# A hybrid streaming encoder on eight cores: the ninth dense visit of a prefix pair moved behind the chain's first product

## The chip, the cores and the metric

The kernel runs on the 8 cores of one Trainium2 chip. The time is the device time, in microseconds (us), of the slowest core of one execution; all times below are us unless marked otherwise. Each core has TensorE (PE in the profile, its weight loads are PEld), VectorE (DVE), ScalarE (ACT), GpSimd (POOL) and SyncE (SP, which issues the DMAs here).

## What is computed

One layer of a streaming encoder: RMSNorm, one combined projection, a sliding-window attention branch and an RWKV-7 branch, a gated merge, SwiGLU and a final RMSNorm, for a prompt of 2048 rows and a sample of 32 rows. The part that sets the order of the work is the recurrence of the RWKV-7 branch:

```python
def step(S, inp):
    r_t, w_t, k_t, v_t, kk_t, a_t = inp
    sa = jnp.einsum('bhij,bhj->bhi', S, -kk_t)
    S = (S * w_t[:, :, None, :] + sa[..., None] * (kk_t * a_t)[:, :, None, :]
         + v_t[..., None] * k_t[:, :, None, :])
    return S, jnp.einsum('bhij,bhj->bhi', S, r_t)
```

Here p = RMSNorm(x) @ w_in gives r, k, v and the low-rank inputs, after a token shift. The state S (8 heads of 64 x 64) has to run over all rows in order.

## The kernel before

Each core owns 256 of the prompt's rows, and computes the state ahead of them itself: it runs the recurrence over the 1792 rows before its own (the prefix), in 7 blocks of 256 rows, then over its own rows and the sample. The recurrence goes by pairs of two chunks of 64 rows, so 128 rows in a pair: pairs 0 to 13 are the prefix, two to a block, 14 and 15 are the core's own, 16 is the sample. A float32 product is split into three products of rounded parts: an operand is rounded to hi, and lo is the remainder.

Four kinds of work are laid over each other, so that in one period of the schedule (TP, 11 steps called HOP) one pair of each stage is worked on:

- the dense projection of a block three periods ahead, 9 planes of 128 columns (keys `P`). A plane is 8 contraction tiles of three matmuls. It is done in two halves, called visits: 4 tiles, so 12 matmuls of 128 x 260, all issued from L814. 18 visits make a block, 9 in each of two periods.
- the elementwise work of the next pair (`elementwise`), which begins on TensorE with the lora product za (L890).
- the inverse of the pair's triangular matrix (`inverse`), products of 32 x 32 and 64 x 64 tiles with copies between: it begins with u, lk and kb0 (L868, L831, L839), goes on with tv (L839), and ends with w (L973) and e (L982).
- the chain over the states (`chain`), which for each pair begins with the product xv (L1005) of `lk` and the values, and ends with the state update of the second chunk on VectorE, s1 (L1804) and s2 (L1808).

Every engine gets one instruction stream. The function `run` builds it: each stage is a generator that yields a tag (a number in time), and the stage with the lowest tag issues next. The tags set only the order on an engine; at run time an instruction starts as soon as the semaphore counts that it waits for are reached and the instruction before it is out of the way. So nothing on an engine can pass an instruction that waits.

The visits' tags come from the table `FILL`, one row for each of a block's two periods, in HOPs from the period's start (L230). Block 1 has its own list, so the table holds for blocks 0 and 2 to 6. Odd-numbered and even-numbered visits together make a plane: the first sets `tag`, the second `mid` and `end` (L208, L209). In the first period of a block the ninth visit is the first half of the fifth plane; in the second period it is the second half of the ninth and last plane. After a plane's end ScalarE evicts the bank (L1160, at `end`), and VectorE does the token shift from the same bank (L1531, at `end` + 0.4).

Other tags near a period's end: e stands at 9.0 HOPs, xv at 10.55 (`ct(p, -0.45)`), the next pair's u at 11.0. xv waits for these counts:

```python
pe.wait_ge(iV, I_V.at(p, "vb"))
pe.wait_ge(iA, I_A.at(p, "kb1"))
if p:
    pe.wait_ge(cV, C_V.all(p - 1))
```

The last of them is s2 of the second chunk of the pair before. On VectorE, s1 and s2 have the tag 8.75. The norm of a later block puts three additions of squares (L1518) on VectorE in the first period of a block, tag 8.6. In the second period of a block the next block's input is rounded in two halves, hi on ScalarE (L1148) and lo on VectorE (L1528); the first rounding needs the last plane's first half, the second one (tag 10.45) needs the last plane done. For the own rows (xff, hhf) both need the last plane done. ScalarE copies xv's result (L1294, tag 10.95) and then kb0's (L1259, tag 0.35 of the next period); za waits for the latter. tv waits for VectorE's cut of lk (L1721).

SyncE starts the weight loads of the own stage, and GpSimd its memsets, when the last plane of block 6 is done.

Of the kernel before, what the change touches and what calls it, by code (L numbers as in the profile page):

```python
# [36 lines left out]
NA = NRW + 6  # L37
DOWN = (8, 8, 6)

FILL = ((0.4, 2.4, 3.6, 4.6, 5.8, 6.6, 7.6, 8.6, 9.5), (0.4, 2.4, 3.6, 4.6, 5.8, 6.6, 7.6, 8.6, 9.5))  # L40

FIRST_FILL = tuple(1.4 + 0.53 * i for i in range(2 * PRE_PLANES))
EVEN = tuple(0.35 + 11 / 15 * i for i in range(15))
# [42 lines left out]
def base(p):  # L86
    return 3 * TP + 20.0 + p * TP
# [124 lines left out]
class Plan:  # L212


    def __init__(self):
        tiles = []

        def add(key, tag, n, parts):
            tiles.append(Tile(key, tag, n, parts))
# [7 lines left out]
        for b in range(NBLK):  # L227
            t0 = base(2 * b) - 3 * TP
            add(("ms", b), 0.5 if b == 0 else t0 - TP + (4.32 if b == 2 else 1.0) * HOP, XB, [None])
            tags = iter([t0 + TP * k + HOP * s for k in range(2) for s in FILL[k]] if b != 1 else [base(0) + HOP * s for s in FIRST_FILL])  # L230
            for i in range(PRE_PLANES):
# [1795 lines left out]
```

## Time and profile before

| what | value |
|---|---|
| median of 3 runs | 967.93 |
| lowest and highest of the runs | 967.2 and 987.23 |
| the profiled execution's own time | 969.82 |
| its span on the slowest core (core 0) | 968.0 |
| spans of the eight cores | 956.9 to 968.0 |
| busy share of the span: TensorE, VectorE, ScalarE, GpSimd | 92%, 65%, 54%, 26% |

The profile is of one execution, on the slowest core. Its own time is 1.8 longer than the span, which goes from the first instruction to the last. In the order of time a row gives the start, the length, the engine, the line, the operation, what it writes and reads, and in square brackets the idle time of the engine just before it and who released it. "Issue" stands where the engine waited for nothing that the profile shows. A row with a count merges equal instructions that follow each other.

### The profile page before, as it was taken

How to read it: one execution, taken by the hardware profiler on the slowest of the kernel's cores; microseconds unless marked ns; L12 is line 12 of the kernel's file. 1: busy time of each engine (PE TensorE's matmuls, PEld its weight loads, DVE VectorE, ACT ScalarE, POOL GpSimd, SP SyncE). 2: the span in 40 equal slices, each digit the busy share in tenths (PEclk: the TensorE clock that was granted, in tenths of full speed). 3: DMA queues.
4: the chain of work that ended last, by engine and by line, in shares of the span. 5: the costliest groups of instructions: out<-in, count | busy, mean ns of one | idle time of the engine just before them, and what ended most of it. 6: DMA issues, size and time to landing. Idle time of an engine off the chain costs nothing.

```text
span 968.0 us, 38027 instructions; the slowest of 8 cores (956.9 to 968.0 us)
## 1 busy us (share of the span) xinstructions
PE 887.5 (92%) x17317; PEld 810.0 (84%) x17317; DVE 631.1 (65%) x1143; ACT 522.1 (54%) x935; POOL 256.3 (26%) x248
## 2 busy tenths in 40 slices
PE   1989999999999999989999997978989999999996
PEld 0878888888888888878888886866888899999996
DVE  5675566667675576776666666756478777777443
ACT  5563655655556456654656464645455555554441
POOL 0131212323122312222213231310003155555431
PEclk9989999999999999989999997989899999999999
DMA  8210100101001001022223321111237555656661
GB/s 257 77 46 3 47 4 4 48 3 47 4 4 47 3 3 65 3 92 68 89 89 90 95 61 57 58 33 60 72 121 268 163 175 182 188 176 180 181 181 46
DMA packets 30880, 82.13 MB, mean 85 GB/s; under 512 B 3584, under 2 KB 13696, under 8 KB 30592
## 3 DMA queue, kind: packets, MB, share of 16 engines
q1 hardware_dynamic: 30720, 79.70, 26.7%
q8 instruction: 137, 2.24, 1.0%
q14 instruction: 23, 0.19, 0.1%
HBM read 77.98 MB, written 1.80 MB: 82 GB/s over the span
## 4 chain that ended last, share of the span: by engine, by line
PE 74%; DVE 11%; ACT 9%; issue 4%; DMA 1%; POOL 1%; DVEq 0%; SPq 0%; ACTq 0%
PE PS L814 48%; PE PS L847 4%; PE PS L857 3%; PE PS L839 2%; ACT L1096 2%; PE PS L1035 2%; ACT wh L1119 2%; DVE wl L1504 2%; PE PS L890 2%; PE PS L1043 2%; PE PS L868 1%; PE PS L1024 1%; ACT nn L1204 1%; PE PS L982 1%; PE PS L831 1%
## 5 line engine op out<-in xcount | busy, mean ns | idle before, releaser
L1119 ACT ACTIVATE wh<-raw 128x1024 fp32r<-128x1024 f32 (+1 forms) x120 | 125.2, 1044 | 128.9 <-PE PS L814 123.6
L814 PE MATMUL PS<-hh,pw_hi 128*128 128x260 f32 x504 | 159.4, 316 | 8.3 <-DVE hl L1528 6.1
L814 PE MATMUL PS<-hl,pw_hi 128*128 128x260 f32 x504 | 144.8, 287 | 0.0
L814 PE MATMUL PS<-hh,pw_lo 128*128 128x260 f32 x504 | 144.6, 287 | 0.0
L1504 DVE TENSOR_TENSOR wl<-raw,wh 128x1024 fp32r<-128x1024 f32 (+1 forms) x86 | 108.6, 1265 | 53.2 <-ACT wh L1119 52.7
L814 PEld LDWEIGHTS PS<-hh,pw_hi 128*128 128x128 f32 x504 | 97.5, 193 | 17.2 <-issue 9.7
L814 PE MATMUL PS<-h2h,wh 128*128 128x260 f32 x352 | 100.2, 285 | 2.2 <-DVE h2l L1647 2.2
L814 PEld LDWEIGHTS PS<-hl,pw_hi 128*128 128x128 f32 x504 | 97.6, 194 | 2.9 <-issue 2.9
L814 PE MATMUL PS<-h2l,wh 128*128 128x260 f32 x352 | 99.9, 284 | 0.0
L814 PE MATMUL PS<-h2h,wl 128*128 128x260 f32 x352 | 99.7, 283 | 0.0
L814 PEld LDWEIGHTS PS<-hh,pw_lo 128*128 128x128 f32 x504 | 97.4, 193 | 0.0
L814 PE MATMUL PS<-hhf,wh 128*128 128x260 f32 (+2 forms) x288 | 94.1, 327 | 1.1 <-DVE wl L1504 0.7
L1474 POOL TENSOR_TENSOR wl<-raw,wh 128x1024 fp32r<-128x1024 f32 (+1 forms) x34 | 79.3, 2333 | 58.9 <-ACT wh L1119 58.9
L1466 POOL TENSOR_SCALAR tt<-pair,parity 128x256 f32<-128x256 f32 x34 | 33.4, 993 | 223.0 <-DVE pair L1733 223.0
L814 PE MATMUL PS<-hlf,wh 128*128 128x260 f32 (+2 forms) x288 | 85.2, 296 | 0.0
L814 PE MATMUL PS<-hhf,wl 128*128 128x260 f32 (+2 forms) x288 | 85.2, 296 | 0.0
L1096 ACT ACT_TABLE_LOAD x43 | 55.2, 1283 | 28.0 <-DVE nn L1679 25.5
L814 PEld LDWEIGHTS PS<-h2h,wh 128*128 128x128 f32 x352 | 66.7, 190 | 2.5 <-DVE h2l L1647 2.4
L814 PEld LDWEIGHTS PS<-h2l,wh 128*128 128x128 f32 x352 | 66.7, 190 | 0.1
L814 PEld LDWEIGHTS PS<-h2h,wl 128*128 128x128 f32 x352 | 66.8, 190 | 0.0
L1531 DVE SCALAR_TENSOR_TENSOR rw<-PS,cst,rw 128x256 f32<-128x256 f32 x63 | 30.2, 480 | 49.5 <-ACT rw L1160 49.3
L814 PEld LDWEIGHTS PS<-hhf,wh 128*128 128x128 f32 x288 | 55.6, 193 | 6.0 <-issue 2.0
(248 smaller groups left out, 2201.2 us busy)
## 6 DMA issues: line engine op xcount, KB each, us to landing
raw<-w SPq DMA_DIRECT2D x96, 512.0 KB, 3.7
raw<-w_down SPq DMA_DIRECT2D x16, 512.0 KB, 3.9
xr<-xpre SPq DMA_DIRECT2D x7, 1040.0 KB, 5.7
pw_raw<-w SPq DMA_DIRECT2D x9, 512.0 KB, 14.0
raw<-w_down SPq DMA_DIRECT2D x8, 384.0 KB, 3.9
xff<-xfull SPq DMA_DIRECT2D x1, 1424.0 KB, 8.4
xres<-xfull SPq DMA_DIRECT2D x1, 1040.0 KB, 8.5
y<-xres SPq DMA_DIRECT2D x8, 130.0 KB, 1.9
```

The lines of the kernel that those rows point to most:

```text
L814: mm = pe.matmul(PS[:, b, 0:n], wt, mov[:, kk_, c0:c0 + n], start=starts and a == 0, stop=stops and a == 2)
L839: mm = pe.transpose(PS[:, b, 128 * j:128 * j + 128], planes_(j), mat[:, M_ID])
L847: mm = pe.matmul(PS[quarter(q), b, 32 * h:32 * h + 32], lhs[quarter(q), h, :], rhs_[quarter(q), h, :], start=True, stop=True)
L857: mm = pe.matmul(out[quarter(q), :, h, :], lhs[quarter(q), h, :], pair[quarter(q), :, h, :], start=True, stop=True)
L890: mm = pe.matmul(PS[:, bk, PW * j:PW * j + PW], lora[rows, 0, 128 * j:128 * j + 128], x1s(p, 0, rows), start=True, stop=True)
L1035: mm = pe.matmul(PS[half(1 - c), (B_RHS, B_UP)[h // 4], CH * n:CH * n + CH], tt[i][half(r), s, :], rhs[half(r), s, :], start=True, stop=True)
L1096: act.preload_act_table_set(name)
L1119: act.activation(wh[i][:, 0:n], raw[raw_buf[u]][:, 0:n], ACT.Copy).then_inc(hi_done, 1)
L1466: pool.tensor_scalar(tt[p % 2][:, :, 32 * k:32 * k + 32], s1[:, 0], parity[:, k:k + 1], None, ALU.mult).then_inc(iG, 1)
L1474: pool.tensor_tensor(wl[i][:, 0:n], raw[raw_buf[u]][:, 0:n], wh[i][:, 0:n], ALU.subtract).then_inc(lo_done["G"], 1)
L1504: dve.tensor_tensor(wl[i][:, 0:n], raw[raw_buf[u]][:, 0:n], wh[i][:, 0:n], ALU.subtract).then_inc(lo_done["V"], 1)
L1531: return dve.scalar_tensor_tensor(out=out, in0=prev, scalar=cst[:, C_MU + i:C_MU + i + 1], in1=out, op0=ALU.mult, op1=ALU.add)
```

## The change

The last number of both rows of the table goes from 9.5 to 10.7:

```diff
-FILL = ((0.4, 2.4, 3.6, 4.6, 5.8, 6.6, 7.6, 8.6, 9.5), (0.4, 2.4, 3.6, 4.6, 5.8, 6.6, 7.6, 8.6, 9.5))
+FILL = ((0.4, 2.4, 3.6, 4.6, 5.8, 6.6, 7.6, 8.6, 10.7), (0.4, 2.4, 3.6, 4.6, 5.8, 6.6, 7.6, 8.6, 10.7))
```

TensorE, end of the second period of block 2, before: the ninth visit's last two matmuls (it stands directly behind e, L982), then xv (L1005) and the next pair's u, lk and kb0.

```order
L814 MATMUL PS<-hl,pw_hi 128x260
L814 MATMUL PS<-hh,pw_lo 128x260
L1005 MATMUL PS<-vs_106,lk_100 64x64 x16
L868 MATMUL PS<-at_85,bk_87 32x32 x32
L831 MATMUL PS<-at_85,bk_87 64x64 x16
L839 MATMUL PS<-mat,bk_87 128x128 x4
```

The same place after: e, then xv, and the visit's first three matmuls behind it.

```order
L982 MATMUL PS<-pair_95,pack_91 32x32 x16
L1005 MATMUL PS<-vs_106,lk_100 64x64 x16
L814 MATMUL PS<-hh,pw_hi 128x260
L814 MATMUL PS<-hl,pw_hi 128x260
L814 MATMUL PS<-hh,pw_lo 128x260
```

So xv has moved ahead of the visit's twelve matmuls, and the visit stands between xv and u. The same exchange is made at ten places, the ends of both periods of blocks 2 to 6. In block 0 no such product stands near the visit, and TensorE's order stays.

ScalarE, at the end of the same block: the two roundings (hh), the copy of e (tt), the eviction of the last plane (rw), the table load and tanh of the pair after, the copy of xv (rhs) and of kb0 (kb).

```order
 L1148 ACTIVATE hh<-xr 128x1040
 L1259 ACTIVATE tt_98<-PS 32x8x32
-L1160 ACTIVATE rw_74<-PS,omu 128x256
 L1096 ACT_TABLE_LOAD
 L1204 ACTIVATE rw_74<-rw_74 64x128
 L1148 ACTIVATE hh<-xr 128x1040
 L1294 ACTIVATE rhs<-PS 128x2x2x128
+L1160 ACTIVATE rw_74<-PS,omu 128x256
 L1259 ACTIVATE kb_104<-PS 128x512
```

The eviction has moved from ahead of the table load to behind the copy of xv. It is so at the ends of blocks 2 to 6. At the end of block 0 the eviction moves behind the second rounding.

VectorE, the same place: the copy of e (tt), the two remainders (hl), the token shift from the last plane's bank (rw), and the next pair's two cuts (pack).

```order
 L1787 COPY tt_98<-PS 32x8x32
-L1528 TENSOR_TENSOR hl<-xr,hh 128x1040
-L1531 SCALAR_TENSOR_TENSOR rw_74<-PS,cst,rw_74 128x256
-L1528 TENSOR_TENSOR hl<-xr,hh 128x1040
+L1528 TENSOR_TENSOR hl<-xr,hh 128x1040 x2
+L1531 SCALAR_TENSOR_TENSOR rw_74<-PS,cst,rw_74 128x256
 L1728 TENSOR_TENSOR pack_90<-PS,cmask 128x256
```

The token shift has moved behind the second remainder. At the ends of first periods ScalarE and VectorE keep their order, since the visit there ends no plane. GpSimd's and SyncE's orders stay everywhere.

## Rows read from the trace of the kernel before

**Rows 1.** Table of stretches: length; PE, PEld, DVE, ACT, POOL busy; clock; DMA
```profile
130.00:420.00 290.00, 281.15 (x7724) 249.33 (x7720) 194.94 (x410) 166.20 (x336) 71.96 (x92) 0.99 0.06 20
```

**Rows 2.** Order of time, TensorE, end of block 2's first period
```profile
132.74 0.69 PE L982 MATMUL PS<-pair,pack 32*32 32x32 f32 x32
133.37 0.39 PE L814 MATMUL PS<-hh,pw_hi 128*128 128x260 f32 x1
...
135.01 0.69 PE L1005 MATMUL PS<-vs,lk 64*64 64x64 f32 x32
...
138.98 1.16 PE L890 MATMUL PS<-rw,lora 64*128 64x128 f32 x16
```

**Rows 3.** Order of time, VectorE, the same place
```profile
131.06 2.56 DVE L1518 TENSOR_TENSOR sq<-sq 128x1040 f32<-128x1040 f32 x3
...
134.10 0.43 DVE L1808 TENSOR_TENSOR st<-st,pcol 128x256 f32<-128x256 f32 x1
```

**Rows 4.** Order of time, TensorE and VectorE, first periods of blocks 5 and 6
```profile
319.92 0.69 PE L982 MATMUL PS<-pair,pack 32*32 32x32 f32 x32
...
385.78 0.69 PE L982 MATMUL PS<-pair,pack 32*32 32x32 f32 x32
...
321.16 0.42 DVE L1808 TENSOR_TENSOR st<-st,pcol 128x256 f32<-128x256 f32 x1
...
384.71 0.43 DVE L1808 TENSOR_TENSOR st<-st,pcol 128x256 f32<-128x256 f32 x1
```

**Rows 5.** Order of time, TensorE and VectorE, second periods of blocks 2, 3, 6
```profile
164.69 0.69 PE L982 MATMUL PS<-pair,pack 32*32 32x32 f32 x32
...
226.29 0.69 PE L982 MATMUL PS<-pair,pack 32*32 32x32 f32 x32
...
417.17 0.69 PE L982 MATMUL PS<-pair,pack 32*32 32x32 f32 x32
...
164.77 0.43 DVE L1808 TENSOR_TENSOR st<-st,pcol 128x256 f32<-128x256 f32 x1
...
226.74 0.42 DVE L1808 TENSOR_TENSOR st<-st,pcol 128x256 f32<-128x256 f32 x1
...
417.61 0.42 DVE L1808 TENSOR_TENSOR st<-st,pcol 128x256 f32<-128x256 f32 x1
```

**Rows 6.** Who waited for whom, TensorE, 150 to 420: total, times, longest
```profile
PE PS L839 <- DVE lk L1721: 1.3, 4, 0.3
PE PS L890 <- ACT kb L1259: 0.9, 4, 0.2
```

**Rows 7.** Order of time, ScalarE, end of block 3's second period
```profile
229.16 1.28 ACT L1096 ACT_TABLE_LOAD   x1
...
232.11 0.58 ACT L1259 ACTIVATE kb<-PS 128x512 f32<-128x512 f32 x1
```

**Rows 8.** Order of time, VectorE and TensorE, the same place
```profile
233.58 0.68 DVE L1721 TENSOR_TENSOR lk<-PS,mask 128x512 f32<-128x512 f32 x1
...
234.32 0.66 PE L839 MATMUL PS<-mat,rw 128*128 128x128 f32 x4 [0.33 <-DVE lk L1721]
```

**Rows 9.** Order of time, TensorE, after block 0 and after block 6
```profile
63.53 1.12 PE L839 MATMUL PS<-mat,rw 128*128 128x128 f32 x4 [0.76 <-DVE lk L1721]
...
425.30 2.08 PE L890 MATMUL PS<-rw,lora 64*128 64x128 f32 x16 [2.38 <-ACT kb L1259]
```

**Rows 10.** Stretches around 300 and 326; order of time, TensorE, behind block 5's first period
```profile
300.00:310.00 10.00, 9.01 (x270) 7.60 (x267) 4.24 (x11) 7.05 (x12) 3.99 (x6) 1.00 0.02 3
326.00:328.00 2.00, 2.00 (x22) 1.88 (x17) 1.46 (x4) 0.36 (x1) 0.73 (x1) 0.50 0.00 0
...
322.18 0.69 PE L1005 MATMUL PS<-vs,lk 64*64 64x64 f32 x32
...
325.60 0.91 PE L831 MATMUL PS<-at,bk 64*64 64x64 f32 x19 [1.66 <-issue]
...
329.57 1.16 PE L890 MATMUL PS<-rw,lora 64*128 64x128 f32 x16
```

## Prediction

> **What bounds the kernel now.** I read the table of stretches first, then TensorE's order of time at the ends of the pairs, then what VectorE and ScalarE do at the same moments, then the list of waits. In the prefix TensorE is the bound: of the 290 us between 130 and 420 it is busy 281.15, at a granted clock of 0.99, while VectorE is busy 194.94 and ScalarE 166.20 [rows 1]. So an instruction that only changes its place on TensorE costs and gains nothing by itself. What counts is whether some instruction on TensorE now finds its operand late, or an operand that was late now comes in time. All that follows is about waits of a few tenths to one microsecond, at ten places.
>
> At the end of a pair's period four things stand in a row on TensorE [rows 2]: the inverse's last product (L982) at 132.74, the ninth dense visit from 133.37, the chain's first product (L1005) at 135.01, and then the next pair's products up to the lora product (L890) at 138.98. They follow each other without a gap, so the visit fills 135.01 - 133.37 = 1.64 us between L982 and L1005, and a small product keeps TensorE for 0.63 (133.37 - 132.74).
>
> L1005 waits for several counters, and the one that comes last is VectorE's second state update of the pair before (L1808, the line `C_V.all(p - 1)`). In the first period of a block VectorE does the sum of squares for a later block just ahead of it: 2.56 us from 131.06, and then the state update ends at 134.10 + 0.43 = 134.53 [rows 3]. Today that is 0.48 before L1005 at 135.01, and nobody sees it, because the visit covers it.
>
> **The change part by part.** Nothing is added or removed. Twelve matmuls, ten times (blocks 2 to 6, two periods each), move from ahead of L1005 to behind it. SyncE and GpSimd keep their order, and no DMA is issued elsewhere. ScalarE and VectorE change their order only where the visit ends a plane, that is at the end of each block.
>
> 1. First period of a block, four times: the cover goes. L1005 now wants to start where the visit did. The handover from VectorE to TensorE takes 0.06: the lk cut ends at 233.58 + 0.68 = 234.26 and the product that waited for it starts at 234.32 [rows 8]. So L1005 starts at 134.53 + 0.06 = 134.59 in place of 133.37, and TensorE stands idle 1.22. By the same subtraction the next two give 1.22 and 1.21, and the fourth 321.16 + 0.42 + 0.06 - (319.92 + 0.63) = 1.09 [rows 4]. I sum 1.22 + 1.22 + 1.21 + 1.09 = 4.74. The fifth such place has none: there the state update ends at 384.71 + 0.43 = 385.14, before L982 has begun at 385.78 [rows 4]; the sum of squares for the own rows stands behind it. What is behind L1005 on TensorE waits with it: the visit, and then the whole next pair. Bounds of this term: 0, if the recorded end of VectorE's update is far later than its signal, and 4.74, which I take, since the 0.06 handover leaves little room.
>
> 2. Second period of a block, five times: L1005 becomes nearly late. At 164.69 + 0.63 = 165.32 it wants to start and the update is done at 164.77 + 0.43 + 0.06 = 165.26: no wait. At the next it is 226.74 + 0.42 + 0.06 - (226.29 + 0.63) = 0.30, and the same at the last, 417.61 + 0.42 + 0.06 - (417.17 + 0.63) = 0.29 [rows 5]; the two between them are like these. Three of the five (the last is counted in part 4) make 3 x 0.30 = 0.90.
>
> 3. The same places, what goes. Today TensorE waits there twice: four times 0.2 for ScalarE's kb copy (0.9 together) and four times 0.3 for VectorE's lk cut (1.3 together) [rows 6]. Today ScalarE's eviction of the block's last plane waits for the visit, and behind the eviction stands a table load of 1.28 [rows 7]. After the change the eviction stands behind the chain's copy, so the table load runs while the visit still runs. The visit ends later by 0.63 (L1005 goes first) + 0.30 = 0.93. The kb copy, now at 232.11, therefore comes at least 1.28 - 0.93 = 0.35 sooner, while TensorE comes to its product 0.30 later: 0.65 of relief against a wait of 0.2, so it goes, four times. VectorE's second remainder follows the same rounding on ScalarE, and the lk cut comes behind it, behind one more eviction than today. I take that wait as gone too. Gain: 0.9 + 1.3 = 2.2 (lower bound 0.9, if the lk wait stays).
>
> 4. The last block's end. There both roundings wait for the whole last plane, so the table load stays behind the visit. ScalarE's chain, and with it the kb copy for which TensorE already waits 2.38 at 425.30 [rows 9], moves by the visit's later end, 0.29 + 0.63 = 0.92. The weight loads of the own stage are released by the same visit and move with it. Cost 0.92; the lower bound is 0, if the moved eviction gave all of it back.
>
> 5. Block 0, before the first pair: only ScalarE's and VectorE's order moves, one eviction behind the second rounding. The kb copy can come one eviction later, but the product behind it waits 0.76 for VectorE's lk cut anyway [rows 9], whose queue holds the same work as before. Cost 0.
>
> Sum: 4.74 + 0.90 - 2.2 + 0.92 = 4.36. What is late next, once L1005 waits: nothing that TensorE meets within the period, since ScalarE and VectorE keep their distance to it. TensorE does not catch up, as it is busy 97% of this stretch, and the own stage begins only when the prefix ends.
>
> The profiled execution took 969.82 (span 968.0 and 1.8 around it), so the sum gives 974.18 on its own terms. It lies 1.89 above the median of the runs, 967.93; the same difference on the median gives 972.3, which I predict.
>
> **The clock.** New gaps could also cost clock. After a gap of 1.66 at 325.60 the granted clock was 0.50, the lower of its two levels, 1.2 GHz [rows 10]. From L1005 to L890 that end of a period took 329.57 - 322.18 = 7.39, against 138.98 - 135.01 = 3.97 elsewhere [rows 2, 10]; less the gap, the fall cost 1.76. But in the ten microseconds from 300, in which TensorE was idle 0.99, the clock stayed at 1.00 [rows 10]. The new gaps of 1.09 to 1.22 lie between the two, nearer to 0.99, so my sum takes no fall. The Trainium skill, page TensorE: Matmul & The Clock Gate, section on a second failure mode of the clock (queue depth-cycling), says that short idle times between groups of matmuls, when they come often enough, make the clock swing between its levels. By that rule the four new gaps would each pay, and the time would be that of the second rival below; the trace agrees with it in one row and not in the other.
>
> **The rivals.**
> First, faster: the state update is not in fact what L1005 finds late, as its signal comes well before the recorded end, so that terms 1 and 2 vanish and the gain of term 3 stays. The point from which it decides is the start of L1005 at the end of the first periods: within 0.1 of L982's end. With the visit's end later by 0.63 alone, time: 967.93 - 2.2 + 0.63 = 966.4. For it speaks that both waits in rows 6 are real and stand on the path. Against it, the 0.06 handover and VectorE's fixed order, in which the 2.56 of squares stand ahead of the update.
> Second, slower by more: each of the four new gaps drops the clock once. Time: 972.3 + 4 x 1.76 = 979.3; one fall alone, 974.1. It decides at a gap length between 0.99 and 1.66, and by what falls on the slowest core. Against it, row for row, the stretch from 300.
> Third, no difference: the idle time is made up in the own stage, where TensorE waits for others anyway (2.38 at 425.30). Then about 968 remains. Against it: these waits begin when the prefix ends.
>
> **How the numbers follow.** Chances: my forecast 0.67, the first rival 0.08, the second (with one to four falls) 0.17, the third 0.08. The range goes from the first rival's 966.4, rounded down to 966, to 979.5, just above the second's four falls; the forecast's own range, from the bounds of terms 3 and 4 and half of term 1, is 969 to 974. A measurement of this kernel tells about 2% from no change, some 19 us; all the cases lie within 12. So faster by over 2% 0.01, within 2% 0.97, slower by over 2% 0.02.
>
> **What would show it.** In the changed profile TensorE should stand idle about 1.1 to 1.2 ahead of L1005, released by VectorE's st, at four ends of first periods, 0.2 to 0.3 at four ends of second ones, and not at the fifth first period. The waits of L890 for kb and of L839 for lk should be gone from the ends of blocks 2 to 5, and the wait for kb at the prefix's end should be near 3. If L1005 shows no wait, terms 1 and 2 are wrong; if the two waits stay, term 3; if stretches at 0.50 stand behind the new gaps, the second rival is right.

## The result, and the profile after

The change made the kernel slower, by less than a single measurement tells apart: 974.93 us median against 968.08, a ratio of 1.0079 (interval 1.0054 to 1.0104), which is 5.2 to 10.1 us. A second measurement gave 1.0077 (1.0059 to 1.0095). The forecast was 4.4 us slower. The sign and the main mechanism came out; one of the gains did not, and the size is about 3 us more than forecast. Most of what follows is about those 3 us.

The list of who waited for whom on TensorE, of the changed kernel, from 130 to 430, that is from ahead of the end of block 2's first period to behind the prefix's last L1005 (us in total, times, longest; [rows 6] has the kernel before):

```profile
PE PS L1005 <- DVE st L1808: 6.1, 8, 1.2
PE PS L1035 <- issue: 2.5, 1, 2.5
PE PS L857 <- issue: 2.1, 1, 2.1
PE PS L847 <- DVE pair L1733: 1.8, 5, 0.4
PE PS L847 <- ACT vs L1259: 1.4, 4, 0.3
```

Three things are to be seen. The first row is new: the chain's first product now waits for VectorE's state update, eight times, 6.1 together. The two rows of [rows 6] are gone. And a row is there that the forecast does not have: L847, a few products behind L890, waits four times for ScalarE's copy of the values, 1.4 together. The two rows marked issue are taken up below.

The end of a first period in the order of time, TensorE and then VectorE of the changed kernel, against [rows 2] and [rows 3]:

```profile
135.28 0.69 PE L982 MATMUL PS<-pair,pack 32*32 32x32 f32 x32
137.21 0.69 PE L1005 MATMUL PS<-vs,lk 64*64 64x64 f32 x32 [1.23 <-DVE st L1808]
137.83 0.39 PE L814 MATMUL PS<-hh,pw_hi 128*128 128x260 f32 x1
139.47 0.76 PE L868 MATMUL PS<-at,bk 64*32 64x32 f32 x64
```

```profile
133.59 2.56 DVE L1518 TENSOR_TENSOR sq<-sq 128x1040 f32<-128x1040 f32 x3
136.18 0.42 DVE L1804 TENSOR_TENSOR st<-st,PS 128x256 f32<-128x256 f32 x1
136.64 0.42 DVE L1808 TENSOR_TENSOR st<-st,pcol 128x256 f32<-128x256 f32 x1
```

VectorE does what it did before, and at the same distance from L982. The update ends at 136.64 + 0.42 = 137.06, and L1005 starts 0.15 later (the forecast took 0.06 for this handover). Before, the visit lay over this; now it stands behind it, at 137.83.

The end of a second period, TensorE and then ScalarE, against [rows 5], [rows 7] and [rows 8]:

```profile
235.58 0.69 PE L1005 MATMUL PS<-vs,lk 64*64 64x64 f32 x32 [0.32 <-DVE st L1808]
...
241.19 1.16 PE L890 MATMUL PS<-rw,lora 64*128 64x128 f32 x16
242.28 0.66 PE L839 MATMUL PS<-mat,rw 128*128 128x128 f32 x4
...
244.11 0.75 PE L847 MATMUL PS<-pack,pack 32*32 32x32 f32 x64 [0.35 <-ACT vs L1259]
```

```profile
236.03 1.28 ACT L1096 ACT_TABLE_LOAD   x1
...
239.91 0.60 ACT L1259 ACTIVATE kb<-PS 128x512 f32<-128x512 f32 x1
242.46 1.14 ACT L1204 ACTIVATE zz__79<-PS,hw 128x128 f32<-128x128 f32 x4 [1.95 <-PE PS L890]
243.47 0.59 ACT L1259 ACTIVATE vs<-PS 64x512 f32<-64x512 f32 x1
```

The same two instructions before, ScalarE's copy of the values and L847:

```profile
235.11 0.59 ACT L1259 ACTIVATE vs<-PS 64x512 f32<-64x512 f32 x1
...
235.85 0.74 PE L847 MATMUL PS<-pack,pack 32*32 32x32 f32 x64
```

After the change the table load runs while TensorE is in the visit, the kb copy is done at 240.51, and L890 and L839 start without a wait. But behind L890 ScalarE has four tanh operations (1.14) and then the copy of the values, done at 244.06. L847 wants that copy, and ScalarE's time from the start of L890 to the start of this copy is the same as before: 243.47 - 241.19 = 2.28, and before, with L890 at 232.83, 235.11 - 232.83 = 2.28. So TensorE, which no longer loses 0.33 ahead of L839, waits 0.35 ahead of L847.

The prefix's end, against [rows 9]:

```profile
427.60 0.69 PE L1005 MATMUL PS<-vs,lk 64*64 64x64 f32 x32 [0.17 <-DVE st L1808]
...
435.73 2.08 PE L890 MATMUL PS<-rw,lora 64*128 64x128 f32 x16 [2.70 <-ACT kb L1259]
```

From the last L982 of the prefix (426.75 here, 417.17 before) to this L890 it was 425.30 - 417.17 = 8.13 and is 435.73 - 426.75 = 8.98: 0.85 more. In the mean of the eight cores it is 9.12, so 0.99 more.

### The profile page after: what moved, and what is told of

It reads as the page before. It is cut to its first block, busy times and chain, and to the rows that moved or that the text cites. A ratio compares the mean times of both kernels' runs of the same rounds, so it can differ in the third digit from the quotient of the medians.

```text
span 978.0 us, 38027 instructions; the slowest of 8 cores (966.8 to 978.0 us)
## 1 busy us (share of the span) xinstructions
PE 888.0 (91%) x17317; PEld 810.1 (83%) x17317; DVE 632.7 (65%) x1143; ACT 520.8 (53%) x935; POOL 259.1 (26%) x248
## 3 DMA queue, kind: packets, MB, share of 16 engines
q8 instruction: 137, 2.24, 0.9%
## 4 chain that ended last, share of the span: by engine, by line
PE 73%; DVE 13%; ACT 9%; issue 4%; DMA 1%; POOL 0%; DVEq 0%; SPq 0%; ACTq 0%
PE PS L814 47%; PE PS L847 4%; PE PS L857 3%; PE PS L890 2%; PE PS L839 2%; ACT L1096 2%; PE PS L1035 2%; ACT wh L1119 1%; DVE xr L1507 1%; PE PS L868 1%; PE PS L831 1%; DVE wl L1504 1%; DVE sq L1518 1%; ACT nn L1204 1%; PE PS L1005 1%
```

## Experiments

The theory: what is lost is L1005's wait for the state update, where the squares stand ahead of it on VectorE, and the later end of the visit at the prefix's end; what is gained at the ends of second periods is small. The rivals: falls of the clock behind the new gaps; a cost of the new order by itself; the moved eviction.

### The visit moved at the ends of first periods only

```diff
-FILL = ((0.4, 2.4, 3.6, 4.6, 5.8, 6.6, 7.6, 8.6, 9.5), ...
+FILL = ((0.4, 2.4, 3.6, 4.6, 5.8, 6.6, 7.6, 8.6, 10.7), ...
```

> The visit is moved only at the ends of first periods (9.5 to 10.7 in the first row of the table alone). Theory: all that is lost there is the wait of the chain's first product (L1005) for VectorE's state update, which stands behind the 2.56 us of squares: four waits of 1.1 to 1.25 us, together 4.9, none at the fifth place, and no change at the ends of second periods (L890 still waits 0.2 for kb, L839 0.3 for lk). Time about 4.9 over the kernel before, ratio 1.005. Rival, the clock: each new gap drops the granted clock once for about 1.7 us more, so 8 to 12 over, with stretches at 0.50 behind the gaps. Rival, the row order on TensorE by itself (issue stalls): the waits are there, and 1 to 2 us of issue gaps come on top on every core.

Measured: ratio 1.0047 (1.0028 to 1.0065). The list of waits, 130 to 420, and the row of the table of stretches for the same time (columns as in [rows 1]):

```profile
PE PS L1005 <- DVE st L1808: 4.9, 4, 1.2
...
PE PS L839 <- DVE lk L1721: 1.3, 4, 0.3
PE PS L890 <- ACT kb L1259: 0.9, 4, 0.2
PE PS L857 <- issue: 0.7, 1, 0.7
...
130.00:420.00 290.00, 278.69 (x7690) 247.15 (x7690) 195.02 (x411) 165.13 (x335) 71.75 (x91) 1.00 0.06 20
```

Four waits, 4.9 us, the old waits still there, no fall of the clock in the whole stretch, on this core or any other: 0.0047 of 968.13 is 4.6 us. The theory's number, and neither rival.

### The visit moved at the ends of second periods only

```diff
-..., (0.4, 2.4, 3.6, 4.6, 5.8, 6.6, 7.6, 8.6, 9.5))
+..., (0.4, 2.4, 3.6, 4.6, 5.8, 6.6, 7.6, 8.6, 10.7))
```

> The visit is moved only at the ends of second periods. Theory: L1005 waits three times 0.3 and once 0.2 (1.1); the waits of L890 for kb and of L839 for lk (2.2) go, but a wait of L847 for ScalarE's copy of the values (4 x 0.35 = 1.4) takes their place; the prefix's end comes 0.6 later because the visit stands behind L1005. Sum about +0.9: ratio 1.001, not to be told from 1. Rival: the moved eviction and the later visit are what costs in the change, so that this half alone shows most of its 7.6 us (ratio 1.005 or more).

Measured: 1.0014 (1.0000 to 1.0028), 1.4 us. The waits, 130 to 420:

```profile
PE PS L857 <- issue: 1.9, 2, 1.3
...
PE PS L1035 <- issue: 1.7, 1, 1.7
PE PS L847 <- ACT vs L1259: 1.4, 4, 0.3
PE PS L1005 <- DVE st L1808: 1.3, 4, 0.3
```

L890 and L839 do not wait, L847 does, and L1005 a little. This half costs little, so the moved eviction is not where most of the time went.

### The whole change, with the squares behind the state update

```diff
-... "add": t + 8.6 * HOP, ...
+... "add": t + 8.8 * HOP, ...
```

> The whole change, and the three additions of squares on VectorE stand behind the state update in place of ahead of it (tag 8.6 to 8.8). Theory: the update then ends about 132.1 in place of 134.5, ahead of the inverse's last product, so L1005 does not wait at any end of a first period; what stays is the second periods' part, +0.9 in all (ratio 1.001), 5 us below the change. Rival: the visit's place costs by itself (clock, issue, the copies that follow), and the time stays near the change's 1.008 though the waits are gone.

Measured: 1.0008 (0.9992 to 1.0023). TensorE and VectorE at the end of block 2's first period:

```profile
135.23 0.69 PE L982 MATMUL PS<-pair,pack 32*32 32x32 f32 x32
135.85 0.69 PE L1005 MATMUL PS<-vs,lk 64*64 64x64 f32 x32
...
133.70 0.42 DVE L1804 TENSOR_TENSOR st<-st,PS 128x256 f32<-128x256 f32 x1 [0.19 <-PE PS L1043]
134.16 0.43 DVE L1808 TENSOR_TENSOR st<-st,pcol 128x256 f32<-128x256 f32 x1
134.50 2.43 DVE L1518 TENSOR_TENSOR sq<-sq 128x1040 f32<-128x1040 f32 x3
```

The update is done at 134.59, ahead of L982's start, and L1005 follows L982 without a gap, although the visit stands where the change puts it. With these four waits the slowdown goes: from 1.0079 to 1.0008. This is the run that shows the main cause: with TensorE's order the same as in the change, hardly anything is lost once the update is early. What comes back is 0.0071, or 6.9 us with some 3 to either side; the four waits are 4.9 of it. The control that follows and the table of idle gaps below bear on the rest.

### The same order of squares in the kernel before

The same edit of the tag, with the table `FILL` as it was.

> The kernel before with the additions of squares behind the state update, the visit where it was: the control of the run with both. Theory: nothing on TensorE waits for either at those places, so 0 (ratio 0.999 to 1.001), with the same waits on TensorE as before. Rival: the earlier state update or the later squares move the time by themselves, by 1 us or more either way, and then that part has to be taken off the other run.

Measured: 0.9985 (0.9965 to 1.0005). The interval holds 1, so the order of the squares alone moves the time by nothing that can be told from none. If its middle is real, 1.5 of the 6.9 us that came back are its own, and against this control the change costs some 0.0023.

### The prefix's last block left as it was

```diff
-... for s in FILL[k]] ...
+... for s in (FILL[k] if k == 0 or b == NBLK - 1 else FILL[1][:8] + (10.7,))] ...
```

Here the first row of the table is that of the kernel before, so this is the run with second periods only, without block 6.

> As the run with second periods only, but block 6, the prefix's last, keeps its visit where it was before. Theory: the last block's end costs 0.9 in the change (the visit behind which both roundings and ScalarE's table load stand ends later), so the time is 0.9 below that run: three waits of L1005 of 0.3 (0.9), four of L847 of 0.35 (1.4), and the 2.2 of L890 and L839 gone, sum +0.1, ratio 1.000; the stretch from the last L982 of block 6 to the next pair's L890 back at 8.1 us or where it was before. Rival: the last end costs nothing (the time stays at 1.0014), or much more than 0.9, as the granted clock falls for longer there, and the ratio is below 0.999.

Measured: 0.9994 (0.9982 to 1.0007), against 1.0014 with block 6, on another chip. The difference of 0.0020 is 1.9 us, with some 1.8 to either side: that does not tell 0.9 from nearly nothing or from 3. The profiles tell more. From the eleventh L982 to the twelfth, mean of the eight cores, they have 42.03 with block 6 and 41.08 without, 0.95 more, and from the eleventh L982 to the next L890 9.08 and 8.13.

### Twice the dose: two visits behind L1005

```diff
-FILL = ((0.4, 2.4, 3.6, 4.6, 5.8, 6.6, 7.6, 8.6, 9.5), ...
+FILL = ((0.4, 2.4, 3.6, 4.6, 5.8, 6.6, 7.6, 10.65, 10.7), ...
```

> At the ends of first periods both the eighth and the ninth visit stand behind the chain's first product (first row of the table: 10.65 and 10.7), second periods as before. Twice the dose: theory says that the cover that goes is 2 x 1.64, so L1005 waits 1.22 + 1.64 = 2.9 at four places and 0.4 at the fifth, together 11.8 (the eviction of the plane and its shift move behind L1005 with it), ratio 1.012, against 4.9 and 1.0047 with one visit. Rival, the clock: gaps of 2.9 let the granted clock fall behind most of them, each for about 1.7 us more, ratio 1.016 to 1.02. Rival, that the idle time is made up later: ratio near 1.005, as with one visit.

Measured: 1.0215 (1.0201 to 1.0229), 20.8 us, nearly twice the theory's 11.8 and above the clock rival's 1.02 too. The wait itself, then the row with the clock behind one of the four gaps:

```profile
PE PS L1005 <- DVE st L1808: 11.4, 4, 2.9
...
202.63 1.13 PE L1005 MATMUL PS<-vs,lk 64*64 64x64 f32 x32 [2.86 <-DVE st L1808]
...
202.00:206.00 4.00, 3.37 (x42) 3.28 (x43) 0.87 (x3) 0.60 (x1) 0.00 (x0) 0.50 0.00 0
```

The four waits are the theory's 2.86 each. Its 0.4 at the fifth place is not there; in its place L982 waits 1.13 for ScalarE's copy of pair, which no expectation had. The rest is the clock rival, at this dose: behind the gap of 2.86 the granted clock is 0.50, the lower level. Over the eight cores, a fall begins at each of the 32 gaps (2.74 to 2.86), at the latest 1.6 behind the gap's end; between 130 and 415 a core spent 20 us on average at the lower level. From the first L982 to the twelfth the profile is 20.5 longer than that of the kernel before, mean of the eight cores: TensorE is idle 12.2 more and busy 8.3 more, with the same instructions. With one visit there is no such fall: neither in the run with first periods only nor in the two profiles of the change does one stand at any of the 96 gaps of 1.12 to 1.24 (eight cores, four gaps, three profiles).

### Two versions for gain

The first: the visit moved in the second periods of blocks 2 to 5, the squares behind the update, and the norm's scalings spaced wider, so that one fewer stands ahead of the update.

```diff
-... for s in FILL[k]] ...
+... for s in (FILL[k] if k == 0 or b == NBLK - 1 else FILL[1][:8] + (10.7,))] ...
...
-... "add": t + 8.6 * HOP, ...
+... "add": t + 8.8 * HOP, ...
...
-yield norm_tag(b, "h") + (0.55 * HOP * k if i else 0)
+yield norm_tag(b, "h") + ((0.59 if 2 < i < NBLK else 0.55) * HOP * k if i else 0)
```

> A version for gain: the visit moved at the ends of second periods of blocks 2 to 5 only; on VectorE the squares stand behind the state update, and the norm's scalings are spaced a little wider (0.59 in place of 0.55), so that the update of second periods has one scaling fewer ahead of it. Theory: L1005 waits nowhere, L890's and L839's waits are gone (2.2), L847's wait for the values (1.4) stays: sum -0.8, ratio 0.999, which is below what the rounds can tell from 1, but the waits can be read. Rival: ratio over 1.001, as the later scaling delays the second rounding on ScalarE and with it the kb copy, and the waits of L890 come back.

Measured: 0.9995 (0.9983 to 1.0007). No row of L1005 is left between 130 and 420; what is:

```profile
PE PS L847 <- ACT vs L1259: 1.4, 4, 0.3
PE PS L857 <- issue: 1.3, 1, 1.3
PE PS L1035 <- issue: 0.9, 1, 0.9
```

The second adds to this ScalarE's copy of the values between the second and the third tanh:

```diff
 for j in range(4):
+    if name == "z" and j == 2:
+        yield et(p, 1.3)
...
+yield it(p, 1.35)
 copy("kb1", ...)
```

> The version for gain, and on ScalarE the copy of the values (va) stands between the second and third of the four tanh operations of z, in place of behind all four; the copy of kb1 behind them. Theory: the four waits of L847 for ScalarE's vs (1.4) were the wait that took the place of those of L890 and L839; with the copy 0.5 to 0.6 us sooner they go, so the sum against the kernel before is -2.2 and the ratio 0.9975 to 0.998, with no wait of L890, L839, L847 for vs or L1005 at the ends of blocks 2 to 5. Rival: the later tanh delay VectorE's scans and the transposes behind them, a wait of L847 or L857 for VectorE takes their place, and the ratio stays at 0.9995 or rises.

Measured: 1.0000 (0.9980 to 1.0020), so the forecast of 0.9975 to 0.998 failed (its upper end is the lower end of the interval), though every wait that it named is gone:

```profile
PE PS L847 <- DVE pair L1736: 1.8, 5, 0.4
PE PS L1035 <- issue: 1.7, 1, 1.7
PE PS L857 <- issue: 1.1, 3, 0.6
PE PS L847 <- issue: 0.3, 1, 0.3
```

The rival that was named does not show either: the wait for VectorE's pair is the old one. What grew are the issue gaps, those in which TensorE waits for nothing that the profile shows. Neither version beats the kernel before by what can be measured.

### The change once more

> The change itself once more, beside the kernel before on this chip, to see whether the sum of its two halves is all of it. Theory: 1.0047 and 1.0014 add up to 1.0061, 5.9 us, which is the waits read in its trace (6.1 of L1005 and 1.4 of L847, less 2.2, and 0.6 to 0.9 at the last end): ratio 1.005 to 1.007. Rival: the halves together cost more than one by one (issue stalls that come only where both are moved, or the clock): ratio 1.008 or more, as measured first.

Measured: 1.0077. That is above the sum of the halves, 1.0061, but the intervals of the three, some 0.0015 to 0.002 each, do not tell the two apart. The profiles help more. The table sums TensorE's idle gaps of 0.15 us and more on each core, from 20 us behind the first L982 to 12 us behind the eleventh, and gives the mean of the eight cores, one profile each:

| kernel | L1005 | L890, L839 at ends | L847 for ScalarE's vs | issue |
|---|---|---|---|---|
| before | 0 | 2.24 | 0 | 1.81 |
| the change | 6.12 | 0 | 1.38 | 3.39 |
| the change once more | 6.11 | 0 | 1.39 | 3.28 |
| the change, squares behind the update | 1.21 | 0 | 1.39 | 1.95 |
| first periods only | 4.88 | 2.22 | 0.04 | 1.48 |
| second periods only | 1.21 | 0 | 1.38 | 2.41 |
| update first | 0 | 0 | 1.39 | 2.05 |
| values between | 0 | 0 | 0 | 3.92 |

In both profiles of the change the issue gaps are about 1.5 longer than before, and they are not in the halves: this speaks for the rival named above, issue gaps that come only where both are moved. Single cores go from 0.8 to 4.4 before and from 1.9 to 5.7 in the change, so the 1.5 is a rough figure. TensorE's order by itself does not bring the 1.5: the run with the squares behind the update has the change's order on TensorE, and 1.95.

The wait for kb at the prefix's end is longer by another 0.72 in the first profile (2.84 to 3.56, mean of the eight cores) and by 0.47 in the second. The sums are 6.12 - 2.24 + 1.38 + 1.58 + 0.72 = 7.56 and 6.11 - 2.24 + 1.39 + 1.47 + 0.47 = 7.20; measured were 7.6 (5.2 to 10.1) and 7.5 (5.7 to 9.2). So TensorE's idle time accounts for the change within what was measured. Why the issue gaps are longer is not shown.

The longest issue gaps also cost clock. On the core of the first list, the granted clock was 0.50 behind the gap of 2.5 at L1035, as it was behind the 1.66 of [rows 10] before:

```profile
182.13 1.12 PE L1035 MATMUL PS<-rhs,tt 64*64 64x64 f32 x16 [2.53 <-issue]
...
183.00:185.00 2.00, 2.00 (x69) 1.74 (x66) 0.00 (x0) 0.59 (x1) 0.52 (x1) 0.50 0.04 8
```

From the first L982 to the eleventh a core spent 3.0 us at the lower level in the first profile of the change, 0.4 in the second and 0.9 in that of the kernel before (means of the eight cores). Over the runs on which the second ratio rests, the mean granted clock is 0.977 for the change and 0.976 for the kernel before. So such falls lengthen single cores, but that the change brings more of them is not shown.

## Why the prediction was right and where its size was off

The median of 974.93 lies in the forecast's whole range of 966 to 979.5, but just above its own narrower range of 969 to 974, and near the second rival's price for a single fall of the clock, 974.1. The time alone would not have told the two apart; the profiles and the runs with one half do. By the five parts:

1. First periods, four times 1.1 to 1.2: right. Forecast 4.74, read 4.88 to 4.93, and 4.6 us measured with this half alone. Moving the squares behind the update took it away, so the cause is shown and not only argued. The fifth place had no wait, as forecast. That three of the four agree to 0.01 (the fourth is 1.23 against 1.09) is partly luck: from the start of L982 to that of L1005 it is 1.93 with the wait and 0.62 without, so 1.31 each and not 1.22, as the handover was 0.15 and not 0.06, while the list counts only from the recorded end of L982.
2. Second periods, 0.30 at three places: right, 0.32 each; at the last 0.27 in the mean of the eight cores (0.17 on the slowest) against 0.29.
3. The two waits that go: here the prediction failed. Its step "I take that wait as gone too. Gain: 0.9 + 1.3 = 2.2" holds for the waits and not for the time. L890 and L839 wait no more, but ScalarE's queue behind L890 is as long as before, and L847 waits there for the values. The gain is 2.24 - 1.38 = 0.86. It is near the lower bound of 0.9 that the prediction kept, but by luck: that bound was for an lk wait that stays, and this wait went. Its sentence that TensorE meets nothing late within the period was wrong by this row.
4. The last block's end: the mechanism was right. Forecast 0.92; read 0.85 on the slowest core, 0.99 in the mean of the eight, and 0.95 between the run with block 6 and the one without. The wait for kb itself is 2.70 on the slowest core and not near 3, as an issue gap of 0.93 stands ahead of it.
5. Block 0: nothing was to come, and its end was not varied by itself; this term stays untested.

The term missing from the sum is the issue gaps, 1.5. With the waits as read, and without these gaps, the table's sum is 6.0; with them it is 7.6.

Of the rivals, the first (faster, since L1005 would not wait) is refuted by eight waits. The third (made up in the own stage) is refuted by the time, and by the stretch from the twelfth L982 to the end: 507.7 before, 507.8 and 507.7 in the two profiles of the change (means of the eight cores). The second, a fall of the clock behind each new gap, does not hold at this length of gap, 0 of 96, and holds at twice the dose, 32 of 32. The Trainium skill, page TensorE: Matmul & The Clock Gate, in its section on queue depth-cycling as a failure mode, says that short idle times between groups of matmuls, when frequent enough, make the clock swing. The traces agree at the waits of 2.74 to 2.86 and do not at those of 1.12 to 1.24, though these come as often.

## What to carry to other kernels

Dense work between a short chain's products is cover: before moving it, look at what ends last for the instruction that it covers, on the other engine, and at what stands ahead of that there; here 2.56 us of additions with time to spare stood ahead of a 0.9 us update that had none, and one number in the other table repaired it. When a wait is taken away, follow the other engine's queue to the next product: a wait that a queue of fixed length causes can come back a few products later (here 2.24 of waits went and 1.38 came). And where TensorE is the bound, a gap of a microsecond cost its length in this kernel (4.6 us for 4.9 of waits), and one of nearly three cost nearly twice (20.8 for 11.4).

## What was not expected of the hardware

A wait of 1.23 us ahead of L1005 left the granted clock alone, at each of 96 places; one of 2.74 to 2.86 was followed by a stretch at 0.50 at each of 32. No sharp step between the two is shown. The issue gaps lie between them, and a fall stands behind some (1.66 in [rows 10], 2.53 above) and not behind others (1.70 at L1035 on core 1 of the change). The length alone does not decide either: in the run with two visits, a fall stands behind the wait of 1.13 ahead of L982 on two of the eight cores.

Issue gaps on TensorE, 1.8 us in the mean of a core before, went to 3.4 with the change, and to 3.9 in the version without the other waits, although the instructions are the same in number. They stand at the products of small tiles (L857 and L1035 above all). Those at L1035 go with the order of the instructions: they are 1.0 to 1.6 in the mean of a core in every run with the visit moved in second periods, nearly all at one place some 13 us behind the end of block 2's second period, and below 0.1 in all other runs. Whether the rest grows because other waits no longer lie over them is not shown.
